# Reordering loads, squares, keys and values, and dropping TensorE's leading constant products, in a gated linear recurrence and short convolution block

**Profiler page.** One profiled execution on the slowest core, in us unless ns is written; L12 is line 12 of the kernel. 1 busy time (PEld: TensorE's weight loads), 2 busy tenths in 40 slices (PEclk: granted clock), 3 DMA queues, 4 the chain that ended last, 5 costly groups with the idle time before them and its releaser, 6 DMA issues.

```text
span 351.8 us, 6360 instructions; the slowest of 8 cores (347.9 to 351.8 us)
## 1 busy us (share of the span) xinstructions
PE 316.7 (90%) x1782; PEld 155.4 (44%) x1782; DVE 236.4 (67%) x403; ACT 218.7 (62%) x423; POOL 41.0 (12%) x97
## 2 busy tenths in 40 slices
PE   5588988997989996599899999999899999997992
PEld 2248544443434442254444444554444445542441
DVE  3636845796976650799877484889875477984565
ACT  3668878869574330985866334895666234768565
POOL 8351100001010210200010021000000011000004
PEclk9999999999999999699999999999999999998998
DMA  7999999998464856300040764000133231600114
GB/s 169 229 229 222 176 178 204 196 181 144 101 140 129 149 201 178 120 2 2 0 121 6 186 171 180 0 2 2 49 72 96 84 121 60 237 5 0 61 61 179
DMA packets 25233, 40.85 MB, mean 116 GB/s; under 512 B 16240, under 2 KB 16368, under 8 KB 24432
## 3 DMA queue, kind: packets, MB, share of 16 engines
q1 hardware_dynamic: 21168, 25.96, 25.2%
q0 software_dynamic: 3744, 14.22, 21.9%
q10 hardware_dynamic: 288, 0.28, 0.2%
HBM read 38.94 MB, written 8.39 MB: 135 GB/s over the span
## 4 chain that ended last, share of the span: by engine, by line
PE 65%; DVE 9%; issue 8%; DMA 7%; ACT 6%; POOL 2%; POOLq 1%; DVEq 0%; ACTq 0%; SPq 0%
PE ps L337 37%; PE ps L441 11%; PE ps L358 5%; DMA mixT<-x 5%; PE ps L458 3%; PE ps L349 2%; DMA xa<-x 2%; DVE xn L925 1%; PE sx L383 1%; ACT Rbf L711 1%; PE tr L433 1%; ACT em L697 1%; PE sx L426 1%; DVE Tst L995 1%; ACT sa L598 1%
## 5 line engine op out<-in xcount | busy, mean ns | idle before, releaser
L337 PE MATMUL ps<-hT,wg 128*128 128x512 bf16 x624 | 143.6, 381 | 0.5 <-ACT sa L768 0.2
L337 PEld LDWEIGHTS ps<-hT,wg 128*128 128x128 bf16 x624 | 60.1, 98 | 69.3 <-issue 4.0
L337 PE MATMUL ps<-hT,wp 128*128 128x512 bf16 x248 | 56.5, 379 | 1.2 <-ACT hT L654 1.2
L441 PE MATMUL ps<-wout,mixT 128*128 128x512 bf16 (+1 forms) x200 | 42.1, 370 | 0.0
L337 PEld LDWEIGHTS ps<-hT,wp 128*128 128x128 bf16 x248 | 23.8, 98 | 28.6 <-issue 1.7
L441 PEld LDWEIGHTS ps<-wout,mixT 128*128 128x128 bf16 x200 | 19.6, 98 | 22.1
L768 ACT ACTIVATE sa<-ps 128x512 f32<-128x512 f32 x30 | 17.5, 598 | 15.4 <-PE ps L337 11.9
L358 PE MATMUL ps<-wp,hT 128*128 128x512 bf16 x96 | 24.3, 399 | 0.0
L598 ACT ACTIVATE sa<-xa 128x1024 bf16<-128x1024 f32 x12 | 12.6, 1053 | 18.0 <-DMA xa<-x 16.0
L925 DVE SCALAR_TENSOR_TENSOR xn<-xa,rstd,gbc 128x1024 bf16<-128x1024 f32 x8 | 10.2, 1281 | 18.5 <-POOL rstd L1259 12.1
L711 ACT ACTIVATE Rbf<-Tst,dec 128x128 bf16<-128x128 f32 x60 | 19.2, 395 | 1.4 <-DVE Tst L995 1.4
(11 more groups left out here) (157 smaller groups left out, 504.2 us busy)
## 6 DMA issues: line engine op xcount, KB each, us to landing
wg<-w_g POOLq DMA_DIRECT2D x5, 1024.0 KB, 43.4
xa<-x SPq DMA_DIRECT2D x9, 512.0 KB, 5.4
bb<-x SPq DMA_DIRECT2D x8, 512.0 KB, 3.8
on<-x SPq DMA_DIRECT2D x8, 512.0 KB, 4.2
out<-on SPq DMA_DIRECT2D x8, 512.0 KB, 3.0
out<-bb SPq DMA_DIRECT2D x7, 512.0 KB, 2.6
wp<-w_p POOLq DMA_DIRECT2D x12, 256.0 KB, 19.3
wout<-w_out POOLq DMA_DIRECT2D x1, 2048.0 KB, 68.6
```

Source lines behind the costliest of these rows:

```text
L337: ins = pe.matmul(bank[:], w, hT[j % 2][:, k, :], start=(k == 0), stop=(k == 7))
L441: ins = pe.matmul(bank[:, 0:b - a], mixT[:, k, i * 128:(i + 1) * 128], wout[:, k, a:b], start=(n == 0), stop=(n == 7))
```

**Starting point.**

- time, median of 3 (range): 353.49 us (353.38 to 354.84)
- time of the profiled execution: 353.3 us
- its span, slowest of 8 cores: 351.8 us (347.9 to 351.8)
- TensorE matmul busy: 316.7 us (90%)
- VectorE busy: 236.4 us (67%)
- ScalarE busy: 218.7 us (62%)
- mean granted TensorE clock, slowest core: 0.982
- chain that ended last: TensorE 65%, VectorE 9%, issue 8%, DMA 7%, ScalarE 6%

**Task.**

```python
h = rmsnorm(x, norm_gain)
proj = einsum('bsd,dc->bsc', h, w_in)                       # 1024 -> 4096 columns
q, f_logit, i_in, z_a, u, gate_b, gate_c, z_b = split(proj) # 512 columns each

f = lb + (1 - lb) * sigmoid(f_logit); log_f = log(f); k = 1 - f
# group A, 4 heads of 128, in chunks of 64 positions (b: running sum of log_f in a chunk):
#   S_t = diag(f_t) S_{t-1} + k_t v_t^T,  o_t = S_t^T q_t
q_dec, k_inv = q * exp(b), k * exp(-b)
scores = where(causal, q_dec @ k_inv^T, 0)
o_a = grouped_rmsnorm(scores @ v + q_dec @ S_before, hgrn_gain, 4) * silu(z_a)
# group B: causal depthwise convolution of width 3
y_b = gate_b * causal_depthwise_conv(gate_c * u, conv_w)
o_b = grouped_rmsnorm(y_b, conv_gain, 8) * silu(z_b)

x = x + einsum('bsc,cd->bsd', concat(o_a, o_b), w_out)
out = rmsnorm(x, final_gain)
```

**Patch.** Seven things change, in the programs of all engines but GpSimd:

- TensorE no longer runs the products of constants (`warm`).
- The first forget products of heads 0, 1 and 2 run in two halves of 256 positions each, head 0's first half before tile 3 is transposed.
- The values of block 0 are computed for two heads and two tiles at a time, with 256 columns a product, where it was one head, four tiles and 128 columns.
- The copies of block 0's transposed keys move from ScalarE to VectorE, behind its keys and queries.
- The squares of x for tiles 4 to 9 and their normalisations stand at other places among tanh, logarithms, exponentials and scans; `square_o(j, 2)` stands before `exps(j + 1, 3)`, and in the last block `square_o(j, 3)` before two normalisations.
- The squares of the outputs and of the convolution wait for TensorE's sum of the square before, not for ScalarE's rstd.
- x tiles 12 and 13 are loaded within block 0, behind the DMA transposes of tiles 10 and 11, and no longer at the head of block 1, behind block 0's stores.

```diff
--- before.py
+++ after.py
@@ -145,11 +145,11 @@
             sem("a_tab"), sem("a_exp"), sem("a_ssq"), sem("a_ln0"), sem("a_rstd"), sem("a_hT"))
         a_tanh, a_v, a_ln, a_en, a_dec, a_ep = (
             sem("a_tanh"), sem("a_v"), sem("a_ln"), sem("a_en"), sem("a_dec"), sem("a_ep"))
-        a_kt, a_R, a_u, a_z, a_ssq2 = sem("a_kt"), sem("a_R"), sem("a_u"), sem("a_z"), sem("a_ssq2")
+        a_R, a_u, a_z, a_ssq2 = sem("a_R"), sem("a_u"), sem("a_z"), sem("a_ssq2")
         a_osq, a_oln, a_ors = sem("a_osq"), sem("a_oln"), sem("a_ors")
         a_csq, a_cln, a_crs = sem("a_csq"), sem("a_cln"), sem("a_crs")
 
-        v_hT = sem("v_hT")
+        v_hT, v_kt = sem("v_hT"), sem("v_kt")
         v_ini, v_pd, v_xn, v_scan, v_ends, v_fix, v_kinv, v_q = (
             sem("v_ini"), sem("v_pd"), sem("v_xn"), sem("v_scan"), sem("v_ends"), sem("v_fix"),
             sem("v_kinv"), sem("v_q"))
@@ -221,7 +221,7 @@
             if kind == "x":
                 return hT_ready(4 * j + i)
             return {GF: a_tanh, GV: a_v, GQ: v_q, GU: a_u, GGC: v_cu, GGB: v_y, "sc": v_scm, "o": v_on,
-                    "so": a_ors, "sc2": a_crs, "k": a_kt}[kind], n
+                    "so": a_ors, "sc2": a_crs, "k": v_kt}[kind], n
 
         def sp_program(sp):
             def load_x(t):
@@ -272,7 +272,7 @@
             sp.dma_start(out=fgbc[:], in_=fg_d).then_inc(d_fgbc, 16)
             for j in range(NB):
                 if j + 2 < NB:
-                    for i in range(4):
+                    for i in range(0 if j == 0 else 2, 4):
                         load_x(4 * j + 8 + i)
                 load_xo(j, 2)
                 if j + 1 < NB:
@@ -283,6 +283,8 @@
                 if j + 2 < NB:
                     for i in range(4):
                         transpose_x(4 * j + 8 + i)
+                        if j == 0 and i >= 2:
+                            load_x(10 + i)
                 load_xo(j, 3)
                 for i in range(4):
                     store(j, i)
@@ -302,18 +304,18 @@
                                        xn_home(t)[:, d * 128:(d + 1) * 128], ident)
                 ins.then_inc(ring.full, 1)
 
-            def first_forget(hf):
+            def first_forget(h, hf):
 
                 if hf == 0:
-                    bank, prev = ps.put((GF, 0, 0))
-                    pe.wait_ge(d_wp[0], 16)
+                    bank, prev = ps.put((GF, 0, h))
+                    pe.wait_ge(d_wp[h], 16)
                 else:
-                    bank, _ = ps.get((GF, 0, 0))
+                    bank, _ = ps.get((GF, 0, h))
                 for t in (2 * hf, 2 * hf + 1):
                     pe.wait_ge(*hT_ready(t))
                 ts = slice(hf * 256, hf * 256 + 256)
                 for k in range(8):
-                    ins = pe.matmul(bank[:, ts], wp[:, 0, k, :], hT[0][:, k, ts], start=(k == 0), stop=(k == 7))
+                    ins = pe.matmul(bank[:, ts], wp[:, h, k, :], hT[0][:, k, ts], start=(k == 0), stop=(k == 7))
                 if hf:
                     ins.then_inc(ps.full, 1)
 
@@ -338,16 +340,20 @@
                                     start=(k == 0), stop=(k == 7))
                 ins.then_inc(ring.full, 1)
 
-            def first_values(h):
-
-                bank, prev = ps.put((GV, 0, h))
+            def first_values(n):
+
+                bank, prev = ps.put((GV, 0, n))
                 if prev:
                     pe.wait_ge(*read(prev))
+                h = n // 2 * 2
                 pe.wait_ge(d_wp[4 + h], 16)
-                for i in range(4):
+                pe.wait_ge(d_wp[5 + h], 16)
+                for i in range(2):
+                    t = n % 2 * 2 + i
                     for k in range(8):
-                        ins = pe.matmul(bank[:, i * 128:(i + 1) * 128], hT[0][:, k, i * 128:(i + 1) * 128],
-                                        wp[:, 4 + h, k, :], start=(k == 0), stop=(k == 7))
+                        ins = pe.matmul(bank[:, i * 256:(i + 1) * 256].rearrange("p (h c) -> p h c", h=2),
+                                        hT[0][:, k, t * 128:(t + 1) * 128],
+                                        wp[:, 4 + h:6 + h, k, :], start=(k == 0), stop=(k == 7))
                 ins.then_inc(ps.full, 1)
 
             def v_tile(j, i):
@@ -391,7 +397,7 @@
                 if i == 0:
                     pe.wait_ge(a_v, 4 * j + 4)
                 if j == 0:
-                    pe.wait_ge(a_kt, i + 1)
+                    pe.wait_ge(v_kt, i + 1)
                 elif i == 0:
                     for h in range(4):
                         pe.wait_ge(d_kt[h], 16 * j)
@@ -463,26 +469,22 @@
                     pe.matmul(halves[hf][:], mixT[:, order[7], 0:128], wout[:, order[7], hf * 512:(hf + 1) * 512],
                               start=False, stop=True).then_inc(ps.full, 1)
 
-            def warm(n):
-
-                for _ in range(n):
-                    pe.matmul(sx.tiles[1][:], avg128, smask[:], start=True, stop=True)
-
-            pe.wait_ge(v_ini, 3)
-            warm(16)
             pe.wait_ge(d_cb, 16)
-            for t in range(4):
+            for t in range(3):
                 transposes(t)
-                warm((8, 4, 2, 0)[t])
-            first_forget(0)
-            first_forget(1)
-            for h in range(1, 4):
-                inproj(0, GF, h)
+            first_forget(0, 0)
+            transposes(3)
+            first_forget(1, 0)
+            first_forget(2, 0)
+            for h in range(3):
+                first_forget(h, 1)
+            inproj(0, GF, 3)
             transposes(4)
             first_values(0)
             transposes(5)
-            for h in range(1, 4):
-                first_values(h)
+            first_values(1)
+            first_values(2)
+            first_values(3)
             inproj(0, GQ, 0)
             transposes(6)
             inproj(0, GQ, 1)
@@ -654,11 +656,6 @@
                 act.copy(out=hT[t // 4 % 2][:, :, i * 128:(i + 1) * 128],
                          in_=src.rearrange("p (q t) -> p q t", q=8)).then_inc(a_hT, 1)
 
-            def first_k(i):
-                bank, full = tr.get(("k", 0, i))
-                act.wait_ge(tr.full, full)
-                act.copy(out=ktok[:, i, :], in_=bank[:, 0:512]).then_inc(a_kt, 1)
-
             def tanh_f(j, h):
                 bank, full = ps.get((GF, j, h))
                 act.wait_ge(ps.full, full)
@@ -666,11 +663,11 @@
                     act.wait_ge(v_kinv, 4 * (j - 1) + h + 1)
                 act.activation(out=tt[:, h, :], in_=bank[:], func=AF.Tanh, scale=0.5).then_inc(a_tanh, 1)
 
-            def first_v(h):
-                bank, full = ps.get((GV, 0, h))
+            def first_v(n):
+                bank, full = ps.get((GV, 0, n))
                 act.wait_ge(ps.full, full)
-                act.copy(out=vbf[0][:, :, h * 128:(h + 1) * 128],
-                         in_=bank[:].rearrange("p (i c) -> p i c", i=4)).then_inc(a_v, 1)
+                act.copy(out=vbf[0][:, n % 2 * 2:n % 2 * 2 + 2, n // 2 * 256:(n // 2 + 1) * 256],
+                         in_=bank[:].rearrange("p (i c) -> p i c", i=2)).then_inc(a_v, 1)
 
             def copy_v(j, i):
                 bank, full = ps.get((GV, j, i))
@@ -716,7 +713,7 @@
                 bank, full = ring.get(("o", j, i))
                 act.wait_ge(ring.full, full)
                 if 4 * j + i:
-                    act.wait_ge(a_ors, 4 * j + i)
+                    act.wait_ge(sx.full, sx.get(("so", (4 * j + i - 1) // 4, (i - 1) % 4))[1])
                 act.activation(out=osq[:], in_=bank[:], func=AF.Square).then_inc(a_osq, 1)
 
             def rstd_o(j, i):
@@ -740,7 +737,7 @@
             def square_y(j, c):
                 act.wait_ge(v_y, 4 * j + c + 1)
                 if 4 * j + c:
-                    act.wait_ge(a_crs, 4 * j + c)
+                    act.wait_ge(tr.full, tr.get(("sc2", (4 * j + c - 1) // 4, (c - 1) % 4))[1])
                 act.activation(out=csq[:], in_=yconv[c], func=AF.Square).then_inc(a_csq, 1)
 
             def rstd_c(j, c):
@@ -783,19 +780,20 @@
             act.wait_ge(v_pd, 1)
             act.activation(out=pd[:, 0:4], in_=pd[:, 0:4], func=AF.Exp).then_inc(a_exp, 1)
             act.activation(out=pd[:, 24:25], in_=epsb[:], func=AF.Tanh).then_inc(a_tab, 1)
+            tanh_f(0, 0)
+            tanh_f(0, 1)
             square_x(4)
-            tanh_f(0, 0)
+            tanh_f(0, 2)
             square_x(5)
-            for h in range(1, 4):
-                tanh_f(0, h)
+            tanh_f(0, 3)
             for h in range(4):
                 log_f(0, h)
+            first_v(0)
+            first_v(1)
+            exps(0, 0)
             square_x(6)
-            first_v(0)
-            exps(0, 0)
-            first_v(1)
+            first_v(2)
             square_x(7)
-            first_v(2)
             exps(0, 1)
             first_v(3)
             copy_hT(4)
@@ -809,12 +807,8 @@
                     if j and i == 1:
                         square_out(4 * j - 1)
```

(37 more changed lines are left out.)

**Forecast.** The prediction took TensorE, busy 317 of 352 us, to bound most of the kernel. Its terms, -7.3 - 1.2 - 4.5 - 1.1 + 1.5 = -12.6 us, gave 341.0 us, range 336.5 to 347.0.

**After the run.** The edit saved 4.2% of the run time.

The changed kernel takes 339.07 us (median of 4 runs, 338.35 to 339.98) where the kernel before takes 354.16 us beside it: a ratio of 0.958, 95% interval 0.954 to 0.961, or 15.1 us less. The profiled execution took 338.35 us, its slowest core a span of 336.8 us. Where some executions of a kernel fell into the chip's slower state, in which the cores of a die show a lower clock, the times given here are medians of the other executions.

A forecast was written before the change was run, and what follows sets the result against it.

The forecast's parts named there:

- the one on the start: First stage: without leading constant products, forget products run slower and square 4 starts about 2 us later; 1.5 us charged.
- the one on the squares: TensorE's four waits for squared outputs hold 7.2 us; squares ahead of other ScalarE work gain 4.5 us.
- two loads of x that were issued too late: Block 1's third score product: TensorE's 7.3 us wait for a mask copy goes when tile 12's load is issued earlier.
- the slower rate: Block 1, behind the 7.3 us wait: five products ran at about 0.47 us instead of 0.22 each; 1.2 us gained.
- The copies of the keys on VectorE: Block 0's transposed keys: the keys' wait of 1.1 us goes with the copies on VectorE.
- The rival, TensorE at the lower rate through the whole first stage: First stage, 14 to 45 us: 26.5 us of busy time nearly double, some 20 us added, about 361 us; chance slower 0.04.

**Why the prediction was right, and where its steps missed.**

The forecast was 12.6 us less, 341.0 us; measured were 15.1 us less, 339.07 us. Direction and size hold. Of its four steps the one on the start failed, the one on the squares failed in the last block, and the other two were mis-sized.

**The main cause: two loads of x that were issued too late.** The forecast said that TensorE's longest wait, 7.3 us in block 1, hung on the load of tile 12, which stood behind block 0's stores in SyncE's order, and that 8.5 us would go, 1.2 of them from products that run slower behind so long a pause. That is shown. With these loads alone moved in the kernel before, it took 345.41 us, 9 us less than without; with them alone put back in the changed kernel, it took 347.11 us, 7.6 us more by the ratios to the kernel before. Between the same products the stretch became 9.2 us shorter, 0.7 us more than forecast. The term that was too small is the slower rate: it took five products, but the whole group behind the wait, in the kernel before, is

```profile
144.99 3.50 PE L358 MATMUL ps<-wp,hT 128*128 128x512 bf16 x8
```

and took 1.89 us in the changed kernel, so 1.6 us went there, and 0.3 us more in the score products around it. Behind the wait the granted clock was 0.50 of 2.4 GHz, that is 1.2 GHz, from 144 to 148 us; in the changed kernel it was 1.00 there. The Trainium skill, page "TensorE: Matmul & The Clock Gate", section "What's actually happening", has these two levels, the lower one after idle time; the trace agrees.

**The squares ahead of other ScalarE work: right in three blocks, wrong in the last.** The forecast counted 4.5 us of the 7.2 us that TensorE waited for squared outputs, some of it in the last block. With these squares, those of x tiles 8 and 9, and what the squares wait for all put back, the kernel took 6.3 us longer up to block 3's first score product, so there the step was undersized. In the last block the move was a loss: with that one square alone put back, the kernel took 335.38 us, 3.7 us less than the change as made. The old wait of 2.3 us was closed by another edit, the earlier convolution normalisation on VectorE, which the forecast did not weigh at all. In the kernel before, ScalarE waited 2.28 us ahead of that square until this normalisation had read the buffer that ScalarE was to write next; with ScalarE's old order and the new VectorE order that wait is gone, and TensorE's is 0.2 us. What the early square does is to stop ScalarE for 1.68 us until the output it squares is there, while the two steps (a logarithm and an exponential each) that compute the normalisation factors of the convolution and of the output before, their rstd, stand behind it with their inputs ready. The last convolution square comes at 303.06 instead of 301.70 us, TensorE waits 2.07 us for it, and on seven of eight cores the 16 products behind it then take 1.5 to 1.7 us more, on the slowest core at a granted clock of 0.50 to 0.53 for most of that time. The mistake was to credit the end of a wait to the edit that moves the awaited instruction, without asking what its new place makes its engine wait for. The Trainium skill, the same page, section "Architectural detail: the array is 16× 32×32, not 1× 128×128", calls the queues of ScalarE and VectorE strictly first in, first out; the 1.68 us agree.

**The slow start without the constant products: charged, and not paid.** The forecast put 1.5 us on it. The delay itself came: the square of x tile 4 starts at 24.7 us instead of 22.7, and the transposes of that tile start at 28.5 us instead of 26.5 on the slowest cores. But the first score product of block 0 starts 0.9 us sooner than before. Taking the constant products alone out of the kernel before left its time as it was (ratio 0.999, 0.997 to 1.000): tile 4's transposes came 1.0 us later, and a pause of 1.1 to 1.6 us that TensorE had on every core in the middle of the values was gone. The forecast took the cost from the rows and did not look at this pause, which the trace marks "issue", as something the removal might touch. Why TensorE paused there is not settled. On the slowest core the pause lasts from 32.5 to 33.8 us, and a packet of instructions for some engine is moved between 31 and 31.5 us; the removed products shift TensorE's program. That would fit instructions that arrive late, but it was not tested. With the constant products put back in the changed kernel, 338.46 us were measured, too near 339.07 to tell whether they are worth the 0.6 us by which the first score product then starts sooner (mean of the cores).

**The copies of the keys on VectorE: smaller than said.** 1.1 us were forecast. The wait of 1.1 us for the copy became one of 0.7 us, so 0.4 us went: a copy takes 0.42 us on VectorE and 0.58 on ScalarE, and the fourth transpose still has to wait until the third copy has emptied the same bank.

**The rival, TensorE at the lower rate through the whole first stage, 361 us:** it fell. From 28.9 us on 16 value products of 256 columns take 1.91 us, 0.11 us from start to start, which is the full rate.

**How near the sum came is in part luck.** Counted by the stretches between the same products, about 0.7 us more from the loads, 0.6 us more from the squares over all blocks, and 1.3 us more from start and keys together make up, less 0.2 us lost late in block 0, the 2.4 us by which the change beat its forecast on the slowest cores (15.0 against 12.6). The squares come out near their 4.5 us only because the larger gain of three blocks and the loss of the last cancel. Without that loss, with the one square put back, the kernel took 335.38 us, which lies below the forecast's range of 336.5 to 347.0.

**What to carry to other kernels.**

Follow the longest wait of the bounding engine back to the transfer that began it; where a queue issues loads and stores in one order, a load that stands behind stores it does not depend on is cheap to move and here was worth 9 us of 354. When an operation is moved ahead in an engine's order, ask also when its own input is there: ahead of ready work it blocks that work, and moves of the same kind won in three blocks and lost 3.7 us in the fourth. A cost at the start counts only if it is still there later on: compare the times at which the same product starts in both kernels.

**What the runs showed of the hardware that was not expected.**

Behind a pause of 2.07 us the products ran slower: in the changed kernel's last block, windows of one microsecond (length, TensorE busy and its products, granted clock, share and rate of DMA) read

```profile
304.00:305.00 1.00, 1.00 (x6) 1.00 0.00 0
305.00:306.00 1.00, 1.00 (x4) 0.53 0.00 0
306.00:307.00 1.00, 1.00 (x4) 0.50 0.00 0
307.00:308.00 1.00, 1.00 (x4) 0.50 0.00 0
308.00:309.00 1.00, 1.00 (x5) 0.76 0.00 0
309.00:310.00 1.00, 1.00 (x6) 1.00 0.00 0
```

The drop shows a microsecond after the products had begun again, and it does not follow every such pause: with the constant products put back, the same wait of 2.07 us had it on three of eight cores instead of seven, and with the two loads put back on two of eight. What decides it no run shows. So two kernels with the same program at the end can differ there by 1.7 us on a core.

At the start the granted clock reads 1.00 in every stretch from 9 to 25 us in which TensorE works, and yet the first eight forget products of 256 columns took 1.91 us in the changed kernel, and eight products of 512 columns, twice the work, later take 1.89 us. There the durations tell the rate, and the clock's row does not.
